# Second block's recurrence: another order of a pair's operations on ScalarE, VectorE and SyncE

## The diff under test

It reorders the lists of a pair's operations on three engines. On ScalarE the Exp of the last factor (`T_EBP`) becomes an operation of its own after the growth Exp, the chunk decay follows it, the output norm's Exp is parted from its Ln and placed after the second token copy, and the output square moves to the next step's start. VectorE's last factor waits for its own Exp (five counts per pair instead of four). On VectorE the bonus, the factor E and the masked copy (`dve_rd`) move ahead, the output scaling and shift move behind the fifth and sixth hop, and result, gate and the second difference of the sums move behind the second level. On SyncE the levels and the small weight load come earlier.

```diff
         def wv_sp(sp, t):
+            at(t, lambda q: sp_levels(sp, q), 1)
             at(t + 2, lambda q: sp_load(sp, q), 2)
-            at(t, lambda q: sp_levels(sp, q), 1)
+            at(t + 2, lambda q: sp_load_lora(sp, q), 2)
             at(t, lambda q: sp_solved_out(sp, q))
-            at(t + 2, lambda q: sp_load_lora(sp, q), 2)
             at(t, lambda q: sp_solved_back(sp, q))
             at(t + 1, lambda q: sp_blocks_out(sp, q), 1)
...
             if not l:
                 pe.wait_ge(wv("levels"), 96 * (v + 1))
+                if v == PAIRS - 1:
+                    pe.wait_ge(wv("ors"), v - 1)
...
             A(ws(T_EB), ws(T_B), ACT.Exp, scale=-SIG_SUM).then_inc(wv("exps"), 1)
+
+        def act_decay_before(act, q):
             act.wait_ge(wv("sums"), 2 * q + 2)
-            A(ws(T_EBP), ws(T_BP), ACT.Exp, scale=-SIG_SUM)
+            A(ws(T_EBP), ws(T_BP), ACT.Exp, scale=-SIG_SUM).then_inc(wv("exps"), 1)
...
             A(ws(T_O2), bank(4), ACT.Ln, bias=SC[:, 2:3])
+
+        def act_out_exp(act, t):
             act.drain()
             A(ws(T_O2), ws(T_O2), ACT.Exp, scale=-0.5).then_inc(wv("ors"), 1)
...
         def wv_act(act, t):
             at(t + 3, lambda p: act_lora(act, p), 2)
             at(t + 1, lambda p: act_level(act, p, 1))
+            at(t, lambda p: act_out_square(act, p))
             at(t + 3, lambda p: act_decay(act, p), 2)
...
             at(t + 3, lambda p: act_growth(act, p), 1)
+            at(t + 3, lambda p: act_decay_before(act, p), 1)
+            at(t + 3, lambda p: act_chunk_decay(act, p), 1)
             at(t, lambda p: act_out_norm(act, p))
             at(t + 3, lambda p: act_token(act, p, 0), 1)
             at(t + 3, lambda p: act_nt(act, p), 1)
             at(t + 3, lambda p: act_token(act, p, 1), 1)
+            at(t, lambda p: act_out_exp(act, p))
             at(t + 3, lambda p: act_token(act, p, 2), 1)
-            at(t + 4, lambda p: act_key_square(act, p), 2)
-            at(t + 3, lambda p: act_chunk_decay(act, p), 1)
             at(t + 2, lambda p: act_level(act, p, 0))
             at(t + 3, lambda p: act_gate(act, p), 1)
+            at(t + 4, lambda p: act_key_square(act, p), 2)
             at(t + 4, lambda p: act_key(act, p), 2)
             at(t + 3, lambda p: act_token(act, p, 3), 1)
-            at(t + 1, lambda p: act_out_square(act, p))
...
         def dve_k(dve, q):
+            dve.wait_ge(wv("exps"), 5 * q + 5)
             V(ws(K_OF(q)), ws(T_KK), ws(T_EBP), ALU.mult).then_inc(wv("factors"), 1)
...
             dve.wait_ge(wv("sg"), q + 1)
+            dve.drain()
             V(ws(kept(q) + T_GS), src(q, T_G), ws(T_SG), ALU.mult).then_inc(wv("gs"), 1)
...
             at(t, lambda p: dve_hop(dve, p, 3))
...
-            at(t - 1, lambda p: dve_out_scale(dve, p))
+            at(t + 2, lambda p: dve_bonus(dve, p), 1)
+            at(t + 2, lambda p: dve_e(dve, p), 1)
             at(t, lambda p: dve_hop(dve, p, 4))
...
             at(t + 1, lambda p: dve_inverse(dve, p))
-            at(t + 2, lambda p: dve_bonus(dve, p), 1)
             at(t, lambda p: dve_hop(dve, p, 5))
-            at(t + 2, lambda p: dve_e(dve, p), 1)
+            at(t + 2, lambda p: dve_rd(dve, p), 1)
+            at(t - 1, lambda p: dve_out_scale(dve, p))
+            at(t, lambda p: dve_hop(dve, p, 6))
             at(t - 1, lambda p: dve_out_shift(dve, p))
-            at(t, lambda p: dve_hop(dve, p, 6))
-            at(t - 1, lambda p: dve_result(dve, p))
-            at(t + 2, lambda p: dve_rd(dve, p), 1)
             at(t + 1, lambda p: dve_level_y(dve, p, 0))
             at(t, lambda p: dve_out(dve, p))
             at(t + 1, lambda p: dve_level_x(dve, p))
-            at(t + 2, lambda p: dve_bv(dve, p))
-            at(t + 2, lambda p: dve_gate(dve, p))
             at(t + 3, lambda p: dve_sums(dve, p), 2)
             at(t + 2, lambda p: dve_ke(dve, p))
-            at(t + 3, lambda p: dve_sums_before(dve, p), 2)
+            at(t + 2, lambda p: dve_bv(dve, p))
             at(t + 1, lambda p: dve_level_y(dve, p, 1))
             at(t + 2, lambda p: dve_re(dve, p))
+            at(t - 1, lambda p: dve_result(dve, p))
+            at(t + 2, lambda p: dve_gate(dve, p))
+            at(t + 3, lambda p: dve_sums_before(dve, p), 2)
             at(t + 3, lambda p: dve_rr(dve, p), 1)
             at(t + 1, lambda p: dve_factors(dve, p))
             at(t + 3, lambda p: dve_key(dve, p), 1)
+            at(t + 3, lambda p: dve_rate_key(dve, p), 1)
             at(t + 1, lambda p: dve_hop(dve, p, 1))
...
-            at(t + 3, lambda p: dve_rate_key(dve, p), 1)
             at(t + 3, lambda p: dve_d(dve, p), 1)
```

More of the change, by code:

```diff
@@ L1807, in first_act @@
                 act_growth(act, 0)
+                act_decay_before(act, 0)
                 act_chunk_decay(act, 0)
@@ L1856, in dve_rr @@
         def dve_rr(dve, q):
-            dve.wait_ge(wv("exps"), 4 * q + 1)
+            dve.wait_ge(wv("exps"), 5 * q + 1)
             V(ws(RR_OF(q)), src(q, T_R), ws(T_EB), ALU.mult)
         def dve_key(dve, q):
-            dve.wait_ge(wv("exps"), 4 * q + 2)
+            dve.wait_ge(wv("exps"), 5 * q + 2)
             STT(ws(T_KK), ws(T_NORM), 1.0 / L2_EPS, ws(T_KK), ALU.min, ALU.mult)
         def dve_rate_key(dve, q):
-            dve.wait_ge(wv("exps"), 4 * q + 3)
+            dve.wait_ge(wv("exps"), 5 * q + 3)
             dve.drain()
@@ L1869, in dve_d @@
         def dve_d(dve, q):
-            dve.wait_ge(wv("exps"), 4 * q + 4)
+            dve.wait_ge(wv("exps"), 5 * q + 4)
             dve.drain()
@@ L2411, in _ @@
             act_level(act, PAIRS - 1, 1)
+            act_out_square(act, PAIRS - 2)
             act_pq(act, PAIRS - 1)
@@ L2415, in _ @@
             act_out_norm(act, PAIRS - 2)
+            act_out_exp(act, PAIRS - 2)
             act.wait_ge(wv("done"), PAIRS - 2)
@@ L2420, in _ @@
             act_out_norm(act, PAIRS - 1)
+            act_out_exp(act, PAIRS - 1)
             last_refill_act(range(8, 10))
```

## What the kernel has to compute

```python
def wkv7_scan(r, w, k, v, kk, a):
    def step(state, inp):
        r_t, w_t, k_t, v_t, kk_t, a_t = inp
        sa = jnp.einsum('bhvk,bhk->bhv', state, -kk_t)
        state = (state * w_t[:, :, None, :]
                 + sa[..., None] * (kk_t * a_t)[:, :, None, :]
                 + v_t[..., None] * k_t[:, :, None, :])
        return state, jnp.einsum('bhvk,bhk->bhv', state, r_t)
    ...

    # in odd_layer: 32 heads of 64
    o = wkv7_scan(r, decay, k, v, kk, a)
    mean = jnp.mean(o, axis=-1, keepdims=True)
    var = jnp.mean(jnp.square(o - mean), axis=-1, keepdims=True)
    o = ((o - mean) * lax.rsqrt(var + GN_EPS)).reshape(B_, S, D) * gn_w + gn_b
    bonus = jnp.sum(r * k * r_k, axis=-1, keepdims=True) * v
    o = (o + bonus.reshape(B_, S, D)) * jax.nn.silu(g)
    return o.astype(x.dtype) @ w_o
```

## Where the time went without the edit

| what | value |
|---|---|
| median of 3 runs | 3540.81 us (3536.66 to 3540.82) |
| the profiled execution: its own time, its span | 3544.45 us, 3542.7 us |
| busy over the span: TensorE, VectorE, ScalarE, GpSimd | 96%, 50%, 40%, 11% |
| granted TensorE clock, mean of the span | 0.981 |
| hops of the recurrence (L1933), first to last | 2905.9 to 3326.8 us |
| 2960 to 3120 us: TensorE, VectorE, ScalarE, GpSimd busy; granted clock | 140.1, 108.0, 126.9, 53.1 us; 0.91 |
| 3120 to 3280 us: the same | 140.1, 115.5, 134.6, 53.7 us; 0.98 |

### Its profile

The page is one execution under the profiler, slowest core; times in us unless marked ns, Lnnn a source line. Parts: engine busy times, 40 slices in busy tenths (PEclk is TensorE's granted clock), DMA queues, the critical chain, the costliest instruction groups (busy, mean ns, idle before and its releaser), DMA issues.

```text
span 3542.7 us, 51340 instructions
## 1 busy us (share of the span) xinstructions
PE 3393.8 (96%) x20948; PEld 2674.7 (75%) x20948; DVE 1759.7 (50%) x2313; ACT 1408.0 (40%) x1607; POOL 385.7 (11%) x718
## 2 busy tenths in 40 slices
PE   7899999999999999999999999999999988888897
PEld 1566888888887887778787867888888866666685
DVE  5645666665566333333323456242424246677445
ACT  1323444433334223333423235232323257888423
POOL 0000232322212000000000000000000023333000
PEclk9999999999999999999999999999999999999898
DMA  9422322323323432222222314333333333332321
GB/s 350 178 72 84 104 92 87 116 96 107 101 89 101 161 131 83 83 71 95 84 88 87 125 62 147 125 123 118 118 118 120 137 76 78 73 71 62 126 95 72
DMA packets 178956, 381.46 MB, mean 108 GB/s; under 512 B 111728, under 2 KB 117104, under 8 KB 145008
## 3 DMA queue, kind: packets, MB, share of 16 engines
q1 hardware_dynamic: 164352, 326.73, 28.0%
q0 software_dynamic: 14448, 52.50, 4.4%
HBM read 342.49 MB, written 35.13 MB: 107 GB/s over the span
## 4 chain that ended last, share of the span: by engine, by line
PE 85%; DVE 4%; DMA 3%; ACT 3%; POOLq 2%; issue 2%; SPq 1%; DVEq 0%; ACTq 0%; POOL 0%
PE PJ L291 19%; PE PJ L293 18%; PE PJ L292 18%; PE AB L291 6%; PE AB L292 6%; PE AB L293 6%; PE AB L230 1%; POOLq L1496 1%; POOLq L1493 1%; DMA WK<-ada 1%; DMA WS<-solved_scratch 1%; PE AB L658 1%; DMA X<-blocks_scratch 1%; DMA solved_scratch<-X 1%; DMA blocks_scratch<-WS 1%
## 5 line engine op out<-in xcount | busy, mean ns | idle before, releaser
L291 PE MATMUL PJ<-XH,WH 128*128 128x512 f32 x2848 | 1131.4, 397 | 16.5 <-DVE XL L414 9.6
L293 PE MATMUL PJ<-XH,WL 128*128 128x512 f32 x2848 | 1112.0, 390 | 0.0
L292 PE MATMUL PJ<-XL,WH 128*128 128x512 f32 x2848 | 1111.1, 390 | 0.0
L322 DVE TENSOR_TENSOR WL<-RAW,WH 128x2048 fp32r<-128x2048 f32 (+2 forms) x239 | 544.8, 2280 | 658.9 <-ACT WH L317 653.4
L317 ACT ACTIVATE WH<-RAW 128x2048 fp32r<-128x2048 f32 (+2 forms) x240 | 453.4, 1889 | 849.4 <-PE PJ L293 589.4
L291 PEld LDWEIGHTS PJ<-XH,WH 128*128 128x128 f32 x2848 | 536.1, 188 | 143.5 <-issue 31.0
L293 PEld LDWEIGHTS PJ<-XH,WL 128*128 128x128 f32 x2848 | 535.9, 188 | 113.3
L292 PEld LDWEIGHTS PJ<-XL,WH 128*128 128x128 f32 x2848 | 536.5, 188 | 111.0 <-issue 3.8
L291 PE MATMUL AB<-XH,WH 128*128 128x512 f32 (+1 forms) x960 | 380.7, 397 | 9.9 <-DVE XL L414 7.7
L292 PE MATMUL AB<-XL,WH 128*128 128x512 f32 (+1 forms) x960 | 375.3, 391 | 0.0
L293 PE MATMUL AB<-XH,WL 128*128 128x512 f32 (+1 forms) x960 | 375.2, 391 | 0.0
(11 more groups left out here) (416 smaller groups left out, 3794.3 us busy)
## 6 DMA issues: line engine op xcount, KB each, us to landing
RAW<-w SPq DMA_DIRECT2D x232, 1024.0 KB, 4.9
WK<-ada SPq DMA_DIRECT2D x32, 1024.0 KB, 5.5
GATE<-gate POOLq DMA_DIRECT2D x64, 256.0 KB, 3.0
rkvg_scratch<-WK POOLq DMA_DIRECT2D x16, 1024.0 KB, 4.7
x_scratch<-X POOLq DMA_DIRECT2D x8, 1024.0 KB, 6.2
X<-rkvg_scratch SPq DMA_DIRECT2D x32, 256.0 KB, 3.7
RAW<-rkvg_scratch SPq DMA_DIRECT2D x32, 256.0 KB, 3.5
X<-xT SPq DMA_DIRECT2D x4, 1024.0 KB, 15.6
```

The costliest lines, as they stand in the source:

```text
L291: nc.tensor.matmul(bank[0:width, n, :], hi, xh, start=first, stop=False)
L292: nc.tensor.matmul(bank[0:width, n, :], hi, xl, start=False, stop=False)
L293: m = nc.tensor.matmul(bank[0:width, n, :], lo, xh, start=False, stop=last)
L322: nc.vector.tensor_tensor(WL[k % 2][:, :, 0:w], narrow(RAW[k % 2], w), WH[k % 2][:, :, 0:w].bitcast(F32), ALU.subtract).then_inc(wl_ready, 1)
```

## A guess before measuring

The prediction took a loop of waits across all engines, advancing two pairs, as the bound; 8 us from the loop plus 11 us of VectorE's wait made 19 us (0.5%), so 3522 us, range 3502 to 3544.

## Timing with the edit

The edit hardly moved the run time (-0.19%).

| what | before | after |
|---|---|---|
| median of 18 runs | 3540.26 us | 3534.83 us |
| ratio, 95% interval | 1 | 0.9981 [0.9973, 0.9988] |
| the profiled execution: its own time, its span | 3544.45, 3542.7 us | 3535.2, 3533.5 us |
| granted TensorE clock, 2905 to 3280 us | 0.95 | 0.93 |

A forecast was written before the change was run, and what follows sets the result against it.

The forecast's parts named there:

- The recurrence runs in a loop over the engines that advances two pairs: Second block's recurrence: waits cross all engines, 29.7 us plus 27.5 us; a microsecond saved is worth half per pair.
- The output norm's Exp behind the copy out: ScalarE, ahead of the next block's copy out: copy 1.1 us earlier, 8 us in all over 14 steady pairs.
- Half of VectorE's 1.6 us wait ahead of the fourth hop returns: VectorE's wait for the output norm's Exp: 22 us over 14 pairs, half counted, 11 us.
- The sums ahead of the bonus product: VectorE: taking the sums before bonus product and result may bring the second level forward a little; counted as nothing.
- The SyncE order moves only issues that fit inside the solve: SyncE's list: the new order moves only issues that fit inside GpSimd's solve; no time counted.
- The strongest way to slower: ScalarE: Exp and table load delay the first level's copy, 1.8 us in 14 pairs, near 3558 us; slower's chance 0.13.

## Looking back

### Why the forecast of 19 us became 5 to 7 us

The main cause: the two moves that the prediction counted (the output norm's Exp behind the copy of the next block out, and the output scaling behind the fifth hop) are worth 0.39% alone (0.9961 [0.9947, 0.9975] of before, 14 us), and the other moves, which it counted as nothing, take back 0.20%, 7 us (by the two intervals 0.04 to 0.36%), so that the whole change stands at 0.9981 [0.9973, 0.9988]. This shows in the way of a block from ScalarE's copy out, through two trips to DRAM and GpSimd's solve, to VectorE's transpose: 28.9 us a pair before, 28.2 us with the two moves alone, 30.2 us in the change.

The other moves do not add up, so the loss is not that of one of them. Two groups were tried on top of the two moves. The late release (result, bonus product and gate later on VectorE) with the new SyncE list (levels ahead of the load) gave 0.9987 and a way of 30.2 us, in a profiled execution 9 us above the median of its runs. ScalarE's other moves cost nothing (0.9959); with them, bonus, E and the rate's key earlier and the second difference of the sums later on VectorE gave 1.0001 and 30.5 us. Both groups together are the change, 0.9981 and 30.2 us. With the old SyncE list (load ahead of the levels) all of VectorE's moves gave 1.0037 and 32.6 us, so the new SyncE list is worth 0.56% there. Why two groups that each cost something cost no more together is open.

- *The recurrence runs in a loop over the engines that advances two pairs; a microsecond from it is worth half a microsecond a pair.* Borne out: from the kernel with the two moves alone to the changed kernel with the old SyncE list the way grew by 4.4 us and the interval between transposes by 2.3 us a pair. The rest of the loop, twice that interval less the way, lay at 24.7 to 25.4 us in every kernel that had the Exp moved.
- *The output norm's Exp behind the copy out takes 1.1 us from the loop, 8 us in all.* Right in kind. The part of the loop from transpose to copy out fell from 26.4 to 24.7 us, 1.7 us; with the Exp put back alone the changed kernel had 26.6 us there again and took 11 us more (1.0013 of before).
- *Half of VectorE's 1.6 us wait ahead of the fourth hop returns, 11 us.* Too large, as far as is known. Both moves together are 14 us alone, not 19; if the Exp has about 11 of them, as in the changed kernel, some 3 us are left for this one, a difference and not a measurement of its own.
- *The sums ahead of the bonus product may bring the second level forward; nothing is counted for it.* This is the step that failed: VectorE's other moves were put at nothing, and with the new SyncE list they cost 7 us. The part from transpose to copy out did get shorter, to 23.2 us at a granted clock of 1.00 against 24.4 us with the two moves alone. But the way grew by 2.0 us, and in 7 of 13 rounds of the loop, against 2 with the two moves alone, the clock was lower and that part took 26.2 us. What the prediction did not look at is the other end of these moves: bonus product and gate are what SyncE's load of the pair after next waits for. The gate went from 3 us ahead of the second level to 2 us behind it, the bonus product from 3.8 to 0.6 us ahead of it. With the levels now ahead of it in SyncE's list as well, the load's start went from 9.8 to 4.3 us ahead of the solve's end, and in some pairs onto the solved block's way out. A later load is not a loss by itself: with only the new SyncE list it started 5.8 us ahead of the solve's end, and the time stayed (1.0001).
- *The SyncE order moves only issues that fit inside the solve.* Wrong. On the kernel before it is so (1.0001 with that list alone). With the late release the old list is 20 us slower than the new one, since the load at its head holds the levels and the solved block's way out behind it: the way out came 3.5 us behind the solve's end, with the new list 0.5 us. With the Exp put back in its old place the two lists were alike (1.0016 and 1.0013).
- *The strongest way to slower was the Exp in front of the first level's copy.* It did not come about: with the Exp there and the output scaling moved, and SyncE's and ScalarE's other operations left as before, the kernel was faster (0.9961).

The way through DRAM grows by more than the issue alone. In the change's chain the solved block's transfer to DRAM took 4.20 us where the issue of the loads had ended 0.04 us ahead of its own, and 2.16 us where it had ended 2.9 us ahead. From the start of its issue to that of the way back it was 4.5 to 6.0 us in the five of 13 pairs with the loads just ahead, 2.9 to 4.3 us in the other eight. The Trainium skill says in "DMA: Bandwidth & Descriptors", section "Queues, rings and completion order", that each DMA engine takes the descriptors of one issuer's ring in order. The trace agrees, with these 2 us between the two transfers; another cause of them was not ruled out.

GpSimd's solve also grew, from 13.4 to 13.9 us a pair. GpSimd's timeline in the kernel after, 3115 to 3120 us, and VectorE's beside it:

```profile
3116.23 0.24 POOL L1497 TENSOR_TENSOR X<-X 128x24 f32<-128x24 f32 x1
3116.61 0.22 POOL L1494 TENSOR_TENSOR X<-X 128x21 f32<-128x21 f32 x1
3116.98 0.55 POOL L1497 TENSOR_TENSOR X<-X 128x21 f32<-128x21 f32 x1
3117.67 0.62 POOL L1494 TENSOR_TENSOR X<-X 128x14 f32<-128x14 f32 x1
3118.43 0.65 POOL L1497 TENSOR_TENSOR X<-X 128x14 f32<-128x14 f32 x1
3119.22 0.47 POOL L1494 TENSOR_TENSOR X<-X 128x8 f32<-128x8 f32 x1
```

```profile
3115.96 0.68 DVE L1907 TENSOR_TENSOR WS<-AB,MAT 128x512 f32<-128x512 f32 x1
3116.74 0.69 DVE L1961 TENSOR_TENSOR WK<-X,WS 128x512 f32<-128x512 f32 x1
3117.52 0.69 DVE L1966 TENSOR_TENSOR WS<-RAW,X 128x512 f32<-128x512 f32 x1
3118.31 0.69 DVE L1863 TENSOR_TENSOR GATE<-X 128x512 f32<-128x512 f32 x1
3118.92 0.71 DVE L1867 TENSOR_TENSOR WS<-X 128x512 f32<-128x512 f32 x1
```

Beside the product that reads PSUM (L1907, tile AB) GpSimd's operations take 0.22 to 0.24 us; beside result, gate, second difference and the next product, whose operands all lie in SBUF, 0.47 to 0.65 us. The change puts these four in a row. The Trainium skill states in "SBUF — State Buffer", section "SBUF: two separate sides", that a VectorE operation with two SBUF inputs and a GpSimd operation that reads SBUF exclude each other at a shared port; the trace agrees, with the 0.2 to 0.4 us that each operation grew. But the order of VectorE's list alone does not set the length of the solve: it was 13.8 us with the second difference still in its old place (bonus, E and the rate's key earlier), and 13.4 us with all of VectorE's moves and the old SyncE list. What these 0.5 us cost in time is not shown.

Not settled: whether bonus, E and the rate's key further forward cost 0.2% by themselves (0.9979 [0.9963, 0.9995] against 0.9959 [0.9945, 0.9973], not clear of noise), and why. In that run the step from the issue of the way back to the transpose was 4.3 us a pair, without it 3.9 us; this fits a transpose that now stands behind both products, and is too little for all of it.

### What to carry to other kernels

When a list is reordered, ask of every operation that moves back what it frees, and which transfer waits for that: a gate off the critical chain set when a load of 1 MB started, and the load what it met. Split a pipelined loop into a few parts that must add up to its period, here the way through DRAM and the rest; gains and losses that cancel in the total then come apart, if the clock is read beside each part. Try a group of moves on more than one kernel before naming it the loss: here the same two edits cost 0.26% on one kernel and gained 0.20% on another. An in-order list of transfers is part of the schedule: a load that waited at its head delayed the solved block's way out behind it, to 3.5 us after the solve's end.

### What was not expected of the hardware

In this loop the clock amplified the waits. TensorE's granted clock over 2905 to 3280 us went from 0.98 with the two moves alone down to 0.90 with the full VectorE list and the old SyncE list. In the chain of the kernel after, the same 32 matmuls of a level (L1581) took

```profile
3102.86 1.97 PE AB L1581 x32
...
3130.70 1.15 PE AB L1581 x32
```

The first followed 2.33 us in which TensorE waited for the transpose, and the mean granted clock in the 7 us from 3102 was 0.56 (mostly the lower of its two levels, 1.2 GHz); the second followed a wait of 0.88 us, at 1.00 (2.4 GHz). So a wait can cost once as a wait and once more in the matmuls behind it: in the kernel after, the part of the loop from transpose to copy out took 23.2 us in the 6 rounds at 1.00 and 26.2 us in the 7 rounds with a lower clock.
